# Dilated attention: bias and mask written into the logits' banks by VectorE instead of TensorE

### What is the reference?

```python
def dilated_branch(q, k, v, rel_bias, dil):
    ...
    logits = jnp.einsum('bnqrhe,bnkrhe->bnrhqk', qs, kb) * (E ** -0.5)
    ...
    bias = rel_bias[t5_bucket(jnp.maximum(j, 0) * dil)]
    valid = (j >= 0)[None] & (j <= BAND)[None] & (key_pos >= 0)
    logits = jnp.where(valid[None, :, None, None], logits + bias, NEG)
    m = jnp.max(logits, axis=-1, keepdims=True)
    e = jnp.exp(logits - m)
    s = jnp.sum(e, axis=-1)
    o = jnp.einsum('bnrhqk,bnkrhe->bnqrhe', e, vb)
    ...
    outs, lses = [], []
    for _, dil in ((128, 1), (512, 4), (2048, 16)): ...
    o_dil = sum over patterns of softmax(lses) * outs
```

### What was edited?

VectorE copies bias and mask from `biasM` into the PSUM tile (both heads in one instruction, bf16 to f32, each head's 128x128 table repeated four times), and TensorE's two matmuls against the identity are left out; the query-key products, all with `start=False`, add to what lies there. That holds for all doubles but the first two of a layer: 74 of 76 in a layer, 148 of 152. The copy stands in VectorE's list ahead of the projection's copies and the multiplications into `mixT` of the same `j`; it waits for the exponential that last read the tile, and the query-key products wait for the copy.

```diff
+NDB_LAYER = 4 * NDB
...
+def seeded(g):
+    return g % NDB_LAYER >= 2
+
+
+def seeds_before(g):
+    return sum(seeded(i) for i in range(g))
...
@@ TensorE, logits(pr, j)
-                if g >= 2:
+                if seeded(g):
+                    nc.tensor.wait_ge(v_seed, seeds_before(g + 1))
+                elif g >= 2:
                     nc.tensor.wait_ge(a_exp, g - 1)
...
-                for hh in range(2):
-                    nc.tensor.matmul(bank(2 * (g % 2) + hh)[:, lo:512], lhsT=ident[:, :],
-                                     rhs=biasM[:, kind, 2 * pr + hh, :].unsqueeze(1).to_broadcast([128, (512 - lo) // 128, 128]),
-                                     start=True, stop=False, skip_group_check=True)
+                if not seeded(g):
+                    for hh in range(2):
+                        nc.tensor.matmul(bank(2 * (g % 2) + hh), lhsT=ident[:, :],
+                                         rhs=biasM[:, kind, 2 * pr + hh, :].unsqueeze(1).to_broadcast([128, 4, 128]),
+                                         start=True, stop=False, skip_group_check=True)
...
@@ VectorE, dilated(l)
+            def seed(pr, j):
+
+                g = (l * 4 + pr) * NDB + j
+                c, kind = DOUBLES[j]
+                lo = 1 if (kind == 0 and c == 0) else 0
+                nc.vector.wait_ge(a_exp, g - 1)
+                v.tensor_copy(out=PP[g % 2][:, :].rearrange("p (h i q) -> p h i q", h=2, i=4)[:, :, lo:4, :],
+                              in_=biasM[:, kind, 2 * pr:2 * pr + 2, :].unsqueeze(2).to_broadcast([128, 2, 4 - lo, 128])).then_inc(v_seed, 1)
+
             for pr in range(4):
                 for j in range(NDB):
+                    if seeded((l * 4 + pr) * NDB + j):
+                        seed(pr, j)
                     if pr < 3 and j in PROJ_AT:
                         project(pr + 1, PROJ_AT.index(j))
```

More of the change, by code:

```diff
@@ L299, in build @@
     v_k0 = S("v_k0")
+    v_seed = S("v_seed")
     v_one, v_vst, v_dq, v_dk, v_amix = S("v_one"), S("v_vst"), S("v_dq"), S("v_dk"), S("v_amix")
```

### What did one profiled run look like?

One profiled execution on the slowest core, in us unless ns is written; L12 is line 12 of the kernel. 1 busy time (PEld: TensorE's weight loads), 2 busy tenths in 40 slices (PEclk: granted clock), 3 DMA queues, 4 the chain that ended last, 5 costly groups with the idle time before them and its releaser, 6 DMA issues.

```text
span 1908.7 us, 32126 instructions; the slowest of 8 cores (1902.8 to 1908.7 us)
## 1 busy us (share of the span) xinstructions
PE 1826.0 (96%) x11728; PEld 887.0 (46%) x11728; DVE 836.6 (44%) x1101; ACT 956.7 (50%) x1566; POOL 102.5 (5%) x110
## 2 busy tenths in 40 slices
PE   5999999899999999999999999999999999999998
PEld 2444455444444444444544454545444444444444
DVE  4557644374330055106574684433833202550075
ACT  7457666775420144016864586667654102440175
POOL 2000000000000000011020000000000000001100
PEclk9999999999999999999999999999999999999999
DMA  9803422743554555664353023257145445456522
GB/s 225 137 1 45 101 51 63 132 135 55 77 80 67 81 74 79 99 96 80 135 128 67 4 43 100 51 101 186 53 67 84 72 67 88 67 86 103 92 86 111
DMA packets 156120, 165.32 MB, mean 87 GB/s; under 512 B 55200, under 2 KB 141376, under 8 KB 155712
## 3 DMA queue, kind: packets, MB, share of 16 engines
q0 software_dynamic: 89584, 93.97, 33.7%
q1 hardware_dynamic: 66384, 69.30, 11.9%
HBM read 234.15 MB, written 23.07 MB: 135 GB/s over the span
## 4 chain that ended last, share of the span: by engine, by line
PE 81%; ACT 7%; issue 6%; DVE 4%; DMA 2%; ACTq 0%; DVEq 0%; SPq 0%; POOL 0%; POOLq 0%
PE pp L338 41%; PE pp L753 22%; PE pp L696 4%; PE pp L576 3%; PE pp L642 2%; ACT ebf L1015 1%; ACT rs L1025 1%; PE pp L601 1%; DMA wbV<-w_in 1%; PE pp L538 1%; PE pp L614 1%; ACT rs L1027 1%; PE pp L649 1%; PE pp L521 1%; PE pp L680 1%
## 5 line engine op out<-in xcount | busy, mean ns | idle before, releaser
L1442 DVE SCALAR_TENSOR_TENSOR hidT<-pp,sqr 128x512 bf16<-128x512 f32 x256 | 173.8, 689 | 413.6 <-ACT sqr L1109 413.4
L1109 ACT ACTIVATE sqr<-pp 128x512 f32<-128x512 f32 x256 | 150.8, 595 | 219.8 <-PE pp L338 188.8
L1128 ACT COPY fbuf<-pp 128x512 f32<-128x512 f32 x64 | 37.3, 583 | 388.2 <-PE pp L753 388.2
L753 PE MATMUL pp<-wbA,hidT 128*128 128x512 bf16 x1024 | 224.9, 379 | 0.0
L753 PE MATMUL pp<-wbB,hidT 128*128 128x512 bf16 x1024 | 224.3, 379 | 0.0
L338 PE MATMUL pp<-x2T,wbB 128*128 128x512 bf16 x1024 | 223.6, 379 | 0.0
L338 PE MATMUL pp<-x2T,wbA 128*128 128x512 bf16 x1024 | 223.6, 379 | 0.0
L338 PEld LDWEIGHTS pp<-x2T,wbB 128*128 128x128 bf16 x1024 | 100.2, 98 | 120.8
L338 PEld LDWEIGHTS pp<-x2T,wbA 128*128 128x128 bf16 x1024 | 100.2, 98 | 120.8
L753 PEld LDWEIGHTS pp<-wbB,hidT 128*128 128x128 bf16 x1024 | 100.0, 98 | 119.9
L753 PEld LDWEIGHTS pp<-wbA,hidT 128*128 128x128 bf16 x1024 | 99.8, 98 | 118.5
(11 more groups left out here) (155 smaller groups left out, 2341.1 us busy)
## 6 DMA issues: line engine op xcount, KB each, us to landing
h<-x SPq DMA_DIRECT2D x32, 512.0 KB, 11.8
wbA<-w_mlp_in POOLq DMA_DIRECT2D x16, 1024.0 KB, 10.2
wbB<-w_mlp_in POOLq DMA_DIRECT2D x16, 1024.0 KB, 9.9
wbA<-w_mlp_out POOLq DMA_DIRECT2D x16, 1024.0 KB, 9.4
wbB<-w_mlp_out POOLq DMA_DIRECT2D x16, 1024.0 KB, 9.4
Vn<-v_natural SPq DMA_DIRECT2D x16, 768.0 KB, 6.0
h_between<-h SPq DMA_DIRECT2D x16, 512.0 KB, 2.7
h<-h_between SPq DMA_DIRECT2D x16, 512.0 KB, 13.3
```

The costliest lines, as they stand in the source:

```text
L753: ins = nc.tensor.matmul(bank(OB[tt]), lhsT=hidT[:, blk * 8 + fc, tt * 128:(tt + 1) * 128], rhs=wb[:, fc, :], start=(blk == 0 and fc == 0) ...
L1109: act_(out=sqr[:, q % 2, :], in_=bank(HB[q % 4]), func=AF.Square).then_inc(a_hsq, 1)
L1128: nc.scalar.copy(out=fbuf[:, tt, ch * 512:(ch + 1) * 512], in_=bank(OB[tt])).then_inc(a_fb, 1)
L1442: v.scalar_tensor_tensor(out=hidT[:, fb * 4 + q // 2, (q % 2) * 512:(q % 2 + 1) * 512], in0=bank(HB[q % 4]), scalar=0.0, in1=sqr[:, q % 2, ...
```

### How long did it take before?

| | |
|---|---|
| time, median of 3 (lowest to highest) | 1909.94 us (1909.02 to 1910.36) |
| profiled execution, span of the slowest core | 1908.7 us |
| spans of the 8 cores | 1902.8 to 1908.7 us |
| TensorE (PE) busy | 1826.0 us, 96% |
| ScalarE (ACT) busy | 956.7 us, 50% |
| VectorE (DVE) busy | 836.6 us, 44% |
| mean granted TensorE clock, by core | 0.992 to 0.997 |

### What was predicted before the run?

TensorE bounded the dilated stage; after the change a closed chain through VectorE's in-order list would. About 65 us more a layer, 130 us in all, shaded to 120, gave 2030 us, range 1985 to 2070.

### Faster or slower?

New time over old: 1.1067, so slower.

| | before | after |
|---|---|---|
| time, median | 1909.65 us | 2114.19 us |
| ratio of after to before, 95% interval | | 1.1067 [1.1051, 1.1082] |
| dilated attention, both layers (median of the cores) | 325.8 us | 528.5 us |
| of it, first layer | 163.4 us | 264.6 us |

The account below looks back on a forecast made before the run.

Parts of the forecast that it names:

- The chain that it named: Dilated stage, second head of each chunk: query-key products, exponential, logarithm, exponential, multiplication and copy run one after another, about 5.2 us.
- the sum of its pieces over a layer, 230 us: Dilated stage: four pairs of chunks were to take about 230 us a layer, against about 166 us before.
- The copy costs 1.2 us.: VectorE's write of bias and mask, 1024 columns: estimated 1.2 us each, 74 a layer, 89 us a layer.
- The ring for the second head: Closed chain from query-key products through ScalarE and VectorE's multiplication to the next copy: about 5.2 us for one double.
- the first head's unit: Values and unit on TensorE, then logarithm, exponential, multiplication, copy and query-key products: 5.6 us for two doubles.
- A chunk of four doubles takes 12 us, 14.5 us with projections.: Dilated stage: 5.2 us, 5.6 us and one double at 1.2 us give about 12 us; projections make it 14.5 us.
- Four pairs make about 230 us.: Dilated stage, one layer: about 230 us, 65 us more than before, about 130 us more over both layers.
- The stage was 166 us.: Dilated stage of one layer before the change: taken as about 166 us.
- The total was shaded down by 10 us: Whole kernel: about 130 us of added time was lowered to 120, since some hand-overs would overlap.
- The matmuls taken off TensorE, 63 us: Dilated stage: removing 148 pairs of bias matmuls, 0.43 us each, would save some 63 us if nothing else intervened.

### Why was the prediction wrong in size and right in cause?

The prediction forecast a slower kernel, 2030 us (1985 to 2070); it took 2114.19 us instead of 1909.65, 204.5 us more where about 120 were forecast. The chain that it named is the one that the runs show; the step that failed is the sum of its pieces over a layer, 230 us, which measured 264.6.

**The main cause is the wait of the query-key products for a copy that stands in VectorE's in-order list behind a multiplication into mixT.** That multiplication waits for ScalarE's logarithm and exponential, and for the second head of a chunk (four doubles, after which one unit of each of the two heads is finished) these come after the exponential of the double just made. So the next double can't begin until exponential, logarithm, exponential, multiplication and copy have run one after the other. With VectorE instructions of the same length, at the same places, into a spare tile, and the identity matmuls kept on TensorE, the kernel took 1942 us without the wait and 2102 us with it. With each copy moved one double ahead in the list, and nothing else changed, it took 1974.8 us: 139 of the 204.5 us came back. With copies only at the 60 doubles where they stand within one double behind such a multiplication, it still lost 171 us.

Point by point:

- *The copy costs 1.2 us.* Right: 1219 ns median, 148 times.
- *The ring for the second head takes 5.2 us for one double, the first head's unit 5.6 us for two doubles.* Right to 0.3 us: 5.43 us (median of 192), and 1.94 + 3.94 = 5.88 us (means of the fourth pair over all cores).
- *A chunk of four doubles takes 12 us, 14.5 us with projections.* A little low: 13.0 us in the pair without projections and 14.2 to 16.2 us with them. A layer has twelve such chunks, nine with projections: by these figures 9 x 14.5 + 3 x 12 = 166.5 us, and 173.8 us were measured.
- *Four pairs make about 230 us.* This step failed. A pair has 19 doubles, three such chunks and seven doubles ahead of them. The forecast gives no working for the 230; beside the chunks it leaves 230 - 166.5 = 63.5 us for the seven of all four pairs, little more than the 56.9 us that they took before. They took 86.8 us (19.8, 24.6, 24.2 and 18.2 us). In them run three projections (but in the last pair) and the last two multiplications of the pair before (but in the first), and the copies for the logits wait behind both. With 7 us more in the chunks, and 3.7 us for the last double up to the output projection, this makes the stage 264 us. What the clock cost lies within these figures.
- *The stage was 166 us.* It was 163 us.
- *TensorE's clock.* The sum had no term for it, though it held long stalls of TensorE. The granted clock fell from 1.00 to 0.74 in the stage, after TensorE had stood idle for up to 5.3 us at a time. Its size, from the trace: a layer's steps from one double to the next add up to 260.6 us; with each replaced by its median among those at full clock (by the shortest, where there were none, as for 41 of the 75) they add up to 251.0 us. By this estimate some 10 us a layer, about 20 us in all, are the clock; as so many steps were never seen at full clock, it can be more, and it was not isolated. The second head's ring took 5.42 us at full and 5.63 us at half clock. With much of the idle time filled by identity matmuls, each double's pair issued three times over, the clock was 0.95 in the stage and the kernel still took 2117.7 us, so it isn't the main cause. The Trainium skill, "TensorE: Matmul & The Clock Gate", in the section "HAM oscillation — how this bites in real kernels", says that gaps in TensorE's work bring it down to the half clock again. The trace agrees: 0.74 with the gaps, 0.95 with them filled.
- *The total was shaded down by 10 us, as some hand-overs would overlap.* Nothing of this shows: the rings took 0.2 to 0.3 us more than forecast, hand-overs included, not less.
- *VectorE's load.* The forecast had counted it only through the chain. By itself, with nothing of the logits waiting for it, it cost 32 us (one execution), for the most part as the projections' copies come later and TensorE waits for them.
- *The matmuls taken off TensorE, 63 us by the forecast's estimate, which it rightly did not count.* They never show. The stage was bound by TensorE (150 of 163 us busy), but after the change it stood waiting for VectorE's copies for 105.5 us in the first layer alone, and time taken out of an engine that waits is worth nothing.

The same page of the Trainium skill, under "Architectural detail", says that VectorE's queue is strictly first in, first out. That is what the chain needs, and the trace agrees: a copy whose tile was free from 337.5 us on began at 342.9 us, behind a multiplication for which VectorE had stood idle 3.15 us. In front of its 64 multiplications it idled 139.2 us over both layers. It had idled 128.6 us there before the change, when no copy for the logits stood behind.

What stays open: how the 65 us that the kernel with the copies one double ahead is still slower than before divide among its load, the rest of the chain and its clock (0.81 in the first stage of its slowest core). Keeping only the 88 copies that did not stand within one double behind a multiplication was expected to cost 50 us at most and cost 92 us. In its trace the next copy in the list, two doubles behind, inherits the wait, so it is not enough to look at what stands directly behind the multiplication.

### What carries over to other kernels?

Before moving work to an engine that looks half idle, look at what its idle time waits for: here VectorE was busy 65 of 163 us, but 64 us of its idle time a layer were a wait for a result that itself hung on the stage's newest tile, and whatever is put behind such a wait inherits it. If the moved work feeds the engine that bounds, follow the ring once round and add it up for every kind of step, the odd ones at the start of a loop too. And place the producer in the list by when its tile is free, not beside its consumer: one double earlier was worth 139 us here.

### What did the runs show of the hardware?

- With no identity matmuls for the 148 doubles, one pair for each, or three pairs (888 matmuls), run in TensorE's stalls, the granted clock of the first stage was 0.74, 0.83 and 0.95, and the stage took 265, 260 and 266 us (median of the cores; in the last two VectorE wrote to SBUF). Where another engine set the pace, a higher clock brought little.
- A projection of eight matmuls of 512 columns took 1.90 us at full clock and 3.60 us at the half clock; in the trace after, both stand within 8 us of each other:

```profile
324.71 3.60 PE L586 MATMUL pp<-xnT,wbA 128*128 128x512 bf16 x8
...
332.00 1.90 PE L586 MATMUL pp<-xnT,wbB 128*128 128x512 bf16 x8
```

- The instruction that wrote 128x1024 f32 into PSUM from bf16 (copy, 1219 ns) and the one that wrote SBUF (maximum of two tensors, 1224 ns) took the same time.
- The Trainium skill, "PSUM — Partial Sum Buffer", in "The four PSUM rules", says that a write by VectorE leaves the bits alone that decide whether a matmul adds or overwrites. By that rule query-key products add to the copy where an earlier matmul has set them; that is how a layer's first two doubles, which still open their banks by a matmul, differ from the others. No run here tests it.
